# A hybrid encoder layer with expert gathers: a finer common order of the engines, a ninth gather slot, and a conv split of 21 to 10

**Trace summary.** One profiled execution on the slowest core, in us unless ns is written; L12 is line 12 of the kernel. 1 busy time (PEld: TensorE's weight loads), 2 busy tenths in 40 slices (PEclk: granted clock), 3 DMA queues, 4 the chain that ended last, 5 costly groups with the idle time before them and its releaser, 6 DMA issues.

```text
span 2828.9 us, 29825 instructions
## 1 busy us (share of the span) xinstructions
PE 1863.6 (66%) x10756; PEld 1263.9 (45%) x10756; DVE 1473.3 (52%) x4021; ACT 816.5 (29%) x1684; POOL 703.8 (25%) x650
## 2 busy tenths in 40 slices
PE   8998697468788776578776477758566733333333
PEld 6886486345566543246455356635354500000000
DVE  0544100355555566655545256667525577657764
ACT  1463601112335333452111136732612210000100
POOL 0000000123322221323322133222213344434442
PEclk9996798778889876789888788966688855555566
DMA  4221144789966786779997799898899999999997
GB/s 163 90 76 59 48 160 161 281 313 364 382 257 263 278 361 219 312 269 418 419 414 304 262 392 418 356 400 342 327 347 408 420 419 419 419 360 419 419 419 309
DMA packets 132562, 881.68 MB, mean 312 GB/s; under 512 B 14656, under 2 KB 21184, under 8 KB 30016
## 3 DMA queue, kind: packets, MB, share of 16 engines
q0 software_dynamic: 92880, 673.75, 59.2%
q1 hardware_dynamic: 24016, 170.32, 15.8%
q10 hardware_dynamic: 15520, 35.72, 3.9%
HBM read 859.75 MB, written 19.98 MB: 311 GB/s over the span
## 4 chain that ended last, share of the span: by engine, by line
PE 39%; DMA 33%; DVE 10%; issue 7%; ACT 7%; POOL 3%; ACTq 0%; SPq 0%; DVEq 0%; POOLq 0%
PE psum L554 17%; DMA uv<-in_exp_uv,idx 16%; PE psum L814 7%; PE psum L834 7%; DMA v<-in_exp_uv,idx 5%; DMA xs<-hx 4%; PE psum L561 3%; DVE uv L1434 3%; POOL uv L529 2%; DMA w<-in_exp_uv,idx 2%; DMA kT<-in_exp_uv,idx 2%; ACT L864 1%; PE psum L675 1%; DMA scs<-work 1%; ACT work L1111 1%
## 5 line engine op out<-in xcount | busy, mean ns | idle before, releaser
L529 POOL DMA_INDIRECT uv<-in_exp_uv,idx x482 | 522.3, 1084 | 1808.3 <-PE psum L814 1170.2
L1434 DVE CUSTOM_DVE_ANT_0 uv<-uv,xs 128x1024 f32<-128x1024 f32 x482 | 584.1, 1223 | 435.1 <-DMA uv<-in_exp_uv,idx 365.1
L814 PE MATMUL psum<-uv,wst 128*32 128x512 f32 x1928 | 467.9, 848 | 460.7 <-DVE wst L1416 391.0
L554 PE MATMUL psum<-xn,w 128*128 128x256 f32 (+1 forms) x3072 | 601.8, 357 | 12.5 <-DMA w<-in_wts 5.9
L554 PEld LDWEIGHTS psum<-xn,w 128*128 128x128 f32 x3072 | 522.2, 198 | 121.0 <-issue 56.4
L814 PEld LDWEIGHTS psum<-uv,wst 128*32 128x32 f32 x1928 | 81.8, 136 | 658.7 <-DVE wst L1416 449.3
L1090 ACT ACTIVATE small<-small 128x4 f32<-128x4 f32 x160 | 32.8, 205 | 960.7 <-DVE small L1434 959.8
L814 PE MATMUL psum<-v,wst 128*32 128x512 f32 x324 | 157.2, 876 | 53.0 <-DVE wst L1416 41.4
L834 PE MATMUL psum<-u,work 128*128 128x256 f32 x640 | 151.8, 399 | 42.9 <-issue 42.9
L834 PEld LDWEIGHTS psum<-u,work 128*128 128x128 f32 x640 | 128.0, 201 | 70.3 <-issue 50.6
L1111 ACT ACTIVATE work<-consts,cols 128x128 f32<-128x128 f32 x512 | 154.5, 393 | 5.3 <-PE psum L834 4.7
(11 more groups left out here) (182 smaller groups left out, 2494.4 us busy)
## 6 DMA issues: line engine op xcount, KB each, us to landing
w<-in_wts SPq DMA_DIRECT2D x144, 1024.0 KB, 9.1
xs<-hx ACTq DMA_DIRECT2D x20, 512.0 KB, 12.8
w<-in_caches SPq DMA_DIRECT2D x8, 1024.0 KB, 9.4
uv<-in_exp_uv,idx POOLq DMA_INDIRECT x482, 14.6
srch<-scs ACTq DMA_DIRECT2D x40, 128.0 KB, 7.6
scs<-work ACTq DMA_DIRECT2D x16, 256.0 KB, 7.7
u<-in_keys SPq DMA_DIRECT2D x3, 1024.0 KB, 8.9
hx<-y ACTq DMA_DIRECT2D x5, 512.0 KB, 7.7
```

The lines of the kernel that those rows point to most:

```text
L529: nc.gpsimd.indirect_dma_start(out=uv[SLOT[m]], out_offset=None, in_=exp_uv, in_offset=bass.IndirectOffsetOnAxis(ap=idx[k % IDX_RING][:, 4 ...
L554: last = nc.tensor.matmul(bank(n)[:, part * T:(part + 1) * T], wslot[position(n) % W_RING][:, k, part * P:(part + 1) * P], halves_of[part] ...
L814: last = nc.tensor.matmul(psum[32 * j:32 * j + 32, s, :], wst[k % 2][:, j, :], uv[SLOT[item_of(4 * k + j)]][:, D + s * 512:D + (s + 1) * 512],
L1434: nc.vector.tensor_tensor_reduce(row, row, xs[:, j, :], 1.0, 0.0, ALU.mult, ALU.add, a_dot[k % 2][:, j:j + 1]).then_inc(dots, 1)
```

**Starting point.**

| what | before |
|---|---|
| median of 3 runs | 2830.9 us |
| the profiled execution's own time | 2831.14 us |
| its span | 2828.9 us |
| busy: TensorE, VectorE, ScalarE, GpSimd | 66%, 52%, 29%, 25% |
| first gather issued | 522.9 us |
| DMA moved | 881.68 MB, 673.75 MB of it gathers |
| GB/s in slices of 70.7 us, 1 to 8 | 163 90 76 59 48 160 161 281 |
| 9 to 20 | 313 364 382 257 263 278 361 219 312 269 418 419 |
| 21 to 31 | 414 304 262 392 418 356 400 342 327 347 408 |
| 32 to 40 | 420 419 419 419 360 419 419 419 309 |

**Reference program.**

```python
def layer_forward(x, ...):
    xn = rms_norm(x, g_mix)
    q, k, v, c, gt = jnp.split(xn @ w_in, SPLITS, axis=-1)
    # q, k: per-head rms_norm; o: differential attention, per-head rms_norm
    attn_out = o @ w_attn_out
    conv_out, conv_state = conv_branch(c, hist, ...)     # GLU, causal depthwise conv (31 taps), LayerNorm, silu, @ w_conv_out
    ga, gc = jnp.split(jax.nn.sigmoid(gt + b_gate), 2, axis=-1)
    h = x + (ga * attn_out + gc * conv_out) @ w_out
    y = h + peer(rms_norm(h, g_ffn), w_pq, sub_keys, expert_u, expert_v)

def peer(xn, ...):                                       # 8 heads, 16 of 128 x 128 experts each
    q = (xt @ w_pq).reshape(PEER_BLOCK, PEER_HEADS, 2, D_KEY_HALF)
    s = jnp.einsum('thpd,hpkd->thpk', q, sub_keys)
    ts, ti = lax.top_k(s, 16)                            # then the best 16 of the 16 x 16 sums: idx
    g = jax.nn.softmax(best_s, axis=-1)
    act = jax.nn.gelu(jnp.einsum('thkd,td->thk', expert_u[idx], xt))
    return jnp.einsum('thk,thkd->td', g * act, expert_v[idx])
```

**Patch.** In the first group VectorE takes 21 of the 31 taps (15 before), so 10 diagonals and matmuls are left. Every weight block is issued in two halves and every conv chunk in three parts, with a payment (and so a place for gathers) after each. A ninth slot of 8 KB per partition takes gathers from the start; room for it comes from dropping `tail`, and from `gffn`, which is now loaded into the work space once in each group. The first gates block comes ahead of the norms that follow attention; gates and projections are blocks of their own in the order. In the first group head 0 is scored right after its own query block. The costs that are paid change with it.

```diff
-DVE_TAPS = (15, 7, 7)
+DVE_TAPS = (21, 7, 7)
+TAP_PARTS = 3
-ROWS = R_GFFN + D
+ROWS = R_GFFN
-COST_QK = (17, 17, 12)
-COST_V = (7, 7, 5)
+COST_CONV = (10, 10, 7)
-COST_MERGE = (14, 14, 9)
-COST_OUT = (7, 7, 4.5)
...
+    def block(name, g, i, cost):
+        for part in range(2):
+            do(name, g, i, part)
+            pay(cost / 2)
+
     for g in range(GROUPS):
         do("norm", g)
         pay(8)
         for j in range(DT):
-            do("glu", g, j)
             if j >= 1:
                 do("glu_out", g, j - 1)
-            pay(COST_GLU[g])
+            block("glu", g, j, COST_GLU[g])
         for s in range(12):
...
-            if s < 8:
-                do("qk", g, s)
-            else:
-                do("values", g, s - 8)
...
             if s < 8:
                 do("diags", g, s)
-                pay(COST_QK[g] / 2)
-                do("conv", g, s)
-            elif s == 8:
-                do("conv_end", g)
+                block("qk", g, s, COST_GLU[g])
+                for part in range(TAP_PARTS):
+                    do("conv", g, s, part)
+                    pay(COST_CONV[g] / TAP_PARTS)
+            else:
+                if s == 8:
+                    do("conv_end", g)
+                block("values", g, s - 8, COST_GLU[g])
             if 2 <= s < 10:
                 do("sums", g, s - 2)
-            pay(COST_QK[g] / 2 if s < 8 else COST_V[g])
...
+        block("gates", g, 0, COST_GLU[g])
         do("lnsum", g)
-        pay(5)
+        pay(2)
         for h in range(HEADS + 1):
             do("onorm", g, h)
             pay(COST_ONORM[g])
         do("lnsq", g)
-        pay(7)
+        pay(4)
         for j in range(DT + 1):
             if j < DT:
-                do("merge", g, j)
+                do("gates_out", g, j)
             if j >= 1:
                 do("merge_out", g, j - 1)
-            pay(COST_MERGE[g])
+            if j < DT:
+                block("project", g, j, COST_GLU[g])
+            if j + 1 < DT:
+                block("gates", g, j + 1, COST_GLU[g])
         for i in range(5):
-            if i < 4:
-                do("out", g, i)
             if i >= 1:
                 do("out_out", g, i - 1)
-            pay(COST_OUT[g])
+            if i < 4:
+                block("out", g, i, COST_GLU[g])
         do("rows", g)
         pay(6)
-        for h in range(PH + 3):
-            if h >= 3:
-                do("scores_out", g, h - 3)
-                weave.scored = PH * FIRST_TILE[g] + (h - 2 if h < PH + 2 else PH * NT[g])
+
+        def scored(h):
+            do("scores_out", g, h)
+            weave.scored = PH * FIRST_TILE[g] + (h + 1 if h < PH - 1 else PH * NT[g])
+
+        first = 0
+        if g == 0:
+            block("query", g, 0, 7)
+            do("query_out", g, 0)
+            do("scores", g, 0)
+            scored(0)
+            first = 1
+        for h in range(first, PH + 3):
+            if h - 3 >= first:
+                scored(h - 3)
+            if first <= h - 1 < PH:
+                do("query_out", g, h - 1)
             if h < PH:
-                do("query", g, h)
-            if 1 <= h < PH + 1:
-                do("query_out", g, h - 1)
-            if 2 <= h < PH + 2:
+                block("query", g, h, COST_GLU[g])
+            if first <= h - 2 < PH:
                 do("scores", g, h - 2)
-            pay(COST_OUT[g])
+            pay(1)
...
-FIRST_SLOTS = 8
+FIRST_SLOTS = 9
...
-    u_r, tail = sb("u", DT * U_T), sb("tail", DT * HIST)
+    u_r = sb("u", DT * U_T)
-    gffn = rows_t[:, R_GFFN:R_GFFN + D]
+    gffn = work[:, 0:D]
             if b == OUT + 2:
...
+                sp.dma_start(gffn, rows_d[:, R_GFFN:R_GFFN + D]).then_inc(gffn_in, 16)
...
-        def by_channel(n, g, halves_of, first=False):
+        def by_channel(n, g, part, rows_of, first=False):
...
-            for m in range(M):
+            for m in range(M * part // TAP_PARTS, M * (part + 1) // TAP_PARTS):
...
-            for k in range(DVE_TAPS[g]):
+            for k in range(DVE_TAPS[g] * part // TAP_PARTS, DVE_TAPS[g] * (part + 1) // TAP_PARTS):
```

More of the change, by code:

```diff
@@ L355, in encoder @@
     u = u_r[:, :].rearrange("p (c t) -> p c t", c=DT)
-    tails = tail[:, :].rearrange("p (c t) -> p c t", c=DT)
+    tails = v_r[:, 2048:2048 + DT * HIST].rearrange("p (c t) -> p c t", c=DT)
     kT = kT_r[:, :].rearrange("p (h t) -> p h t", h=HEADS)
@@ L423, in encoder @@
     spread_ps = psum[:, 7, 0:32].rearrange("p (j k c) -> p j k c", j=4, k=2)
-    keys_in, head_ready = sem("keys_in"), sem("head_ready")
+    keys_in, gffn_in, head_ready = sem("keys_in"), sem("gffn_in"), sem("head_ready")
     consts_in, hist_in, xT_in, x_in, xs_in = [sem(n) for n in ("consts_in", "hist_in", "xT_in", "x_in", "xs_in")]
@@ L459, in _ @@
         sp.dma_start(cols[:, :], cols_d).then_inc(consts_in, 16)
-        sp.dma_start(rows_t[:, :], rows_d).then_inc(consts_in, 16)
+        sp.dma_start(rows_t[:, :], rows_d[:, 0:ROWS]).then_inc(consts_in, 16)
         def load(at):
@@ L545, in begin, with by_token @@
                 pe.wait_ge(blk_act if emptied_by_act((n - 3) % BLOCKS) else blk_dve, emptied(n - 3))
-        def by_channel(n, g, halves_of, first=False):
+        def by_channel(n, g, part, rows_of, first=False):
             T = T_OF[g]
[L550 to L563, removed]
+            if part == 0:
+                begin(n)
+            for k in range(DT):
+                if first and part == 0:
+                    pe.wait_ge(xn_ready, DT * g + k + 1)
+                last = nc.tensor.matmul(bank(n)[:, part * T:(part + 1) * T], wslot[position(n) % W_RING][:, k, part * P:(part + 1) * P],
+                                        rows_of[:, k, :], start=(k == 0), stop=(k == DT - 1))
+            if part == 1:
+                last.then_inc(blk_ps, 1)
+        def by_token(n, g, part, rows_of):
+            if part == 0:
+                begin(n)
+            if NT[g] == 2:
+                steps = [(part, k) for k in range(DT)]
+            else:
+                steps = [(0, k) for k in range(DT // 2 * part, DT // 2 * (part + 1))]
+            for t, k in steps:
+                last = nc.tensor.matmul(bank(n)[:, t * 256:(t + 1) * 256], rows_of[:, k, t * P:(t + 1) * P], wslot[position(n) % W_RING][:, k, :],
+                                        start=(k == 0), stop=(k == DT - 1))
+            if part == 1:
+                last.then_inc(blk_ps, 1)
         def aux_free(a):
@@ L587, in glu @@
         @front.part
[L588 to L591, removed]
+        def glu(g, j, part):
+            by_channel(block_number(g, GLU + j), g, part, xn[g], first=(j == 0))
         @front.part
@@ L601, in qk, with values @@
         @front.part
[L602 to L605, removed]
+        def qk(g, i, part):
+            by_channel(block_number(g, QK + i), g, part, xn[g])
         @front.part
[L608 to L611, removed]
+        def values(g, i, part):
+            by_token(block_number(g, V + i), g, part, xn[g])
         def attend_streams(k):
@@ L739, in merge, with gates, project, out @@
         @front.part
[L740 to L744, removed]
-            if j == 0:
-                pe.wait_ge(o_ready, HEADS * (g + 1))
-                pe.wait_ge(y_ready, DT * (g + 1))
-            by_channel(n + 1, g, (q_o[g], y[g]))
+        def gates(g, j, part):
+            by_channel(block_number(g, MERGE + 2 * j), g, part, xn[g])
+        @front.part
+        def project(g, j, part):
+            if j == 0:
+                if part == 0:
+                    pe.wait_ge(o_ready, HEADS * (g + 1))
+                else:
+                    pe.wait_ge(y_ready, DT * (g + 1))
+            by_channel(block_number(g, MERGE + 2 * j + 1), g, part, (q_o[g], y[g])[part])
         @front.part
[L751 to L754, removed]
+        def out(g, i, part):
+            if i == 0 and part == 0:
                 pe.wait_ge(m_ready, DT * (g + 1))
-            by_token(n, g, m_of[g])
+            by_token(block_number(g, OUT + i), g, part, m_of[g])
         @front.part
@@ L770, in query @@
         @front.part
[L771 to L774, removed]
+        def query(g, h, part):
+            if h == 0 and part == 0:
                 pe.wait_ge(x2T_done, tile_of(g, NT[g] - 1) + 1)
-            by_channel(n, g, (xn[g], xn[g]))
+            by_channel(block_number(g, PQ + h), g, part, xn[g])
         @front.part
@@ L818, in conv @@
         @front.part
-        def conv(g, j):
+        def conv(g, j, part):
             T, M = T_OF[g], chunks(g)
-            if j == 0:
+            if j == 0 and part == 0:
                 if g == LIVE:
@@ L834, in conv @@
                 nc.tensor.matmul(conv_sum[:, 0:T], diag[d % DIAGS], src, start=(m == 0), stop=(m == M - 1)).then_inc(diag_used, 1)
-            nc.tensor.matmul(conv_sum[:, 511:512], ones, ones[:, 0:1], start=True, stop=True).then_inc(conv_ps, 1)
+            if part == TAP_PARTS - 1:
```

(20 more changed lines are left out.)

**Estimate beforehand.** The prediction took the stream of 640 expert gathers, which cannot start before the first group is routed, to set the end. It summed 2831 - 35 - 60 + 20 to about 2755 us, range 2680 to 2825 us.

**After the run.** Faster: a run takes 0.85% less time than it did.

The change is a little faster: 2806.45 us median (2804.04 to 2808.35) against 2832.06 us, a ratio of 0.9915 with a 95% interval of 0.9894 to 0.9936. The direction was forecast and the time lies in the range, but the gain is 26 us where 76 us were forecast.

What follows compares the result with a forecast made beforehand.

Steps and rivals of the forecast that it cites:

- a ninth slot and shorter pieces between gathers: Fronts of groups 1 and 2: less waiting between gather queue, VectorE and TensorE, about 60 us off.
- The prediction's own rival: In-order engines wait more often, the ninth slot only queues longer, tail gathers eat the gain: 2850 us; slower had chance 0.11.
- The forecast of 35 us for the first group: First group: fewer conv matmuls, gates block ahead of the norms and early scoring of head 0, together 35 us off.
- Fewer conv matmuls take 21 us off the first group: First group's conv, paced by TensorE: six fewer matmuls per step, 2.6 us each step, 21 us over eight steps.
- The gates block ahead of the norms takes 7 us out of the merge stretch: First group's merge stretch: moving the gates block ahead takes one block of 6.9 us out, 7 us.
- Scoring the first head early brings the first gather 15 us forward, 8 of them to the end: First group: head 0 scored after one query block instead of three, first gather some 15 us sooner, 8 counted.
- Fewer payments leave gathers to the tail and cost 20 us: Paid costs in group 1 fall from 592.5 to 555.5, 16 gathers fewer: up to 39 us more at the tail, 20 counted.

**Why the prediction was wrong, and where it was right.**

**What set the measured time.** The whole gain equals that of one part: 21 taps instead of 15 on VectorE in the first group, alone in the kernel before, gave 2813 us (ratio 0.9923, 0.9899 to 0.9946; the whole change 0.9915, 0.9894 to 0.9936), and the change without it took 2831 us, no less than before. The rest of the change held gains too, but gave them back, mainly at one place: the loop that routes a group. A payment is a place in the common order at which gathers and searches may be issued, and the change put payments between a query block and the scores of an earlier head. Putting them behind the scores, with the same sum of payments and no early scoring, took the time from 2797 to 2758 us. Those 40 us are the main cause of a gain of 26 instead of 76 us. The first group's eight query copies show the loss: from first to last they took 115 us before, 160 us with the change, 144 us without the early scoring, and 114 us with the payments behind the scores as well.

**The step that failed.** The prediction took 60 us off for a ninth slot and shorter pieces between gathers. It counted every new place for gathers as a gain and put at nothing what such a place costs where a round trip hangs on it. The slot and the pieces gave 31 us, and the places in the routing loop cost 40 us. The prediction's own rival, that the engines wait for each other more often in a finer order, was the mechanism; it had a small chance and no term in the sum. That the time still lies in the range of 2680 to 2825 us is little merit: the range is 145 us wide, and errors of both signs met in it. Nor do the 2758 us of the last kernel confirm the 2755 us of the forecast, as most of its terms came out otherwise.

**How the loop loses them.** The chain of the changed kernel in the routing stretch, in order of time (start us, us, what); scs is the scores' round trip through memory, a store and then the load srch<-scs; L1372 to L1412 is the search of a head, L819 the matmuls that spread its result, L572 half a query block, L805 the scores and L1084 their copy:

```profile
534.76 7.72 DMA scs<-work
542.50 3.54 DMA srch<-scs
546.06 0.50 DVE srch L1372 x2
...
553.57 0.75 DVE srch L1412 x2
554.84 0.61 PE psum L819 x32
555.46 5.04 PE psum L572 x16
560.50 0.91 PE psum L805 x8
561.42 0.61 ACT work L1084
562.12 9.67 DMA scs<-work
571.81 4.84 DMA srch<-scs
576.67 0.50 DVE srch L1372 x2
...
584.18 0.74 DVE srch L1412 x2
585.46 0.61 PE psum L819 x32
```

Each head goes round one closed circle: store, load, search, spread, and only then the rest of a query block (5.04 us) and the scores (0.91 us) that the next store needs. From spread to spread it takes 30.6 us. With the payment behind the scores, and no early scoring, the same chain reads (the search is L1375 to L1415 here, the spread L822, the copy L1087, a dot product L1459):

```profile
522.51 7.26 DMA scs<-work
529.79 7.17 DMA srch<-scs
...
544.48 0.74 DVE srch L1415 x2
545.75 0.66 PE psum L822 x32
546.69 1.13 DVE uv L1459
547.98 0.59 ACT work L1087
548.66 2.00 DMA scs<-work
550.68 2.01 DMA srch<-scs
552.72 0.50 DVE srch L1375 x2
...
560.22 0.75 DVE srch L1415 x2
```

Here the scores of the next head stand ahead of the spread on TensorE and are done when it ends; between the spread and the next store stand a dot product on VectorE and the copy of those scores. From the end of one search to that of the next it takes 15.7 us. Some 10.5 us of the difference to 30.6 us are the store and the load, which took 4.0 us together here and 14.5 us there; the rest is the work between. How much of that is order and how much is traffic was not tested apart, and this kernel has a slow pair too, at 522.51 us. TensorE's waits at the spread, in the routing stretch of the changed kernel, of the one without early scoring, and then of this one (us in total, times, longest), fall to less than half:

```profile
PE psum L819 <- DVEq L1421: 44.9, 3, 20.6
```

```profile
PE psum L821 <- DVEq L1423: 50.8, 3, 20.3
```

```profile
PE psum L822 <- DVEq L1424: 20.1, 3, 10.8
```

The Trainium skill, in "PSUM — Partial Sum Buffer", section "Engine vs sequencer instructions", says that matmuls start and complete in program order; the rows of the changed kernel agree, as the scores at 560.50 us come only behind the spread at 554.84 us that waited for VectorE.

**Point by point.** (The forecast of 35 us for the first group added 21, 7 and 8 us, which make 36.)

- *Fewer conv matmuls take 21 us off the first group.* Right in mechanism and size: the conv matmuls of a step fell from 6.91 to 4.32 us, TensorE stayed the pacer, and undoing the taps cost 24 us at the end.
- *The gates block ahead of the norms takes 7 us out of the merge stretch.* Wrong, and this was to be read from the order: TensorE ran that block before, too, from 322 us on, while it waited for the normed conv output, which let it go on at 330 us; the merge stretch that begins there has 15 of the 16 blocks (x480 at 32 a block), and 14.5 after the change (x464). Taking it there again gains nothing (the merge stretch fell by 2 us), and ahead of the norms it holds them up. With the block put back the last normed head came 4 us sooner, and the kernel took 2798 instead of 2806 us.
- *Scoring the first head early brings the first gather 15 us forward, 8 of them to the end.* The first gather did come 14 us sooner by this (33.8 us in all, 20 of them from the front, by the first query copy). But the first head's 16 gathers need the other heads behind them, and those became later. Without the early scoring the kernel took 2797 us, so it gained nothing and perhaps cost 9 us.
- *A ninth slot and shorter pieces take 60 us off.* Too much by about half, before the loss in the routing loop: eight slots instead of nine cost 23 us, whole blocks and chunks 8 us, together 31 us. The shorter pieces shortened the second group's GLU and conv stretch by 22 us (319 to 297 us), but 14 us of that did not reach the end: they lost 4.5 us while the first group was routed and 8 us in the third group's front. The 936 us that the estimate of 60 us leaned on were the waits of the gathers into one tile; with the others GpSimd waited 1046 us for TensorE, and 1004 us after the change.
- *Fewer payments leave gathers to the tail and cost 20 us.* Wrong in sign. The tail did become longer by 32 us, but with the payments of the second group restored the kernel took 2822 instead of 2806 us, since a gather costs an estimated 3.7 us inside the front (62 us for 17 of them) and 2.6 us in the tail (591 us for 227). I had priced the tail and not the front.

Undone one at a time, the parts make 24 + 23 + 15 + 8 - 9 - 8 - 40 = 13 us of gain where 26 us were measured. The 13 us between are not accounted for; each run's time has an interval of 4 to 9 us to either side, the last value was measured with the early scoring undone, and parts need not add. The early scoring (9 us), the place of the gates block (8 us) and the shorter pieces (8 us) are not clear of the noise by themselves, as the intervals of their runs overlap that of the whole change.

**What to carry to other kernels.**

When engines walk one common order, each piece that waits for a round trip (store, load, search) should stand behind everything that starts the next round; a new place for other work is only free where nothing behind it feeds the circle. Here it cost 40 us of 2797 us. A lead won before the bound stream starts reached the end here (24 us of the conv), while a lead that started the stream's first item alone (14 us) did not. And before work is moved between an overlapped stage and a tail, price it in both: here an estimated 3.7 us against 2.6 us for one gather.

**What the runs showed of the hardware.**

The round trip of a head's scores was slow where the DMA moved much else and quick where it did not. With the changed order the 256 KB stores in the chain took 7.72 and 9.67 us and the loads behind them 3.54 and 4.84 us; with the payments behind the scores the pair at 548.66 us took 2.00 and 2.01 us, and the pair at 522.51 us 7.26 and 7.17 us. What the DMA moved meanwhile, in 40 slices of 462 to 652 us of the changed kernel, and then of 464 to 607 us with the payments behind the scores:

```profile
GB/s 3 0 273 31 31 220 211 397 421 419 428 416 419 426 421 419 423 74 0 3 228 407 419 354 1 0 0 259 397 419 116 0 76 409 425 429 421 423 418 65
```

```profile
GB/s 0 0 199 94 213 80 250 156 164 164 235 209 250 424 417 426 417 422 429 410 420 424 291 36 79 277 351 415 406 132 330 431 423 420 388 406 441 414 431 426
```

The two slow stores ran in slices of 407 to 423 GB/s (the 16th and 17th, the 22nd and 23rd), the quick pair in those of 36 and 79 GB/s (the 24th and 25th), the slow pair of the same kernel in those of 410 to 429 GB/s (the 17th to the 21st). No run changed the traffic alone, so the link is read from these rows and not tested. The Trainium skill, in "DMA: Bandwidth & Descriptors", section "Anatomy of one DMA — SWDGE (gpsimd) path", gives a fixed part of about 2.0 us and the bytes over 436 GB/s for DMAs that GpSimd issues, by which we estimate 2.6 us for 256 KB and 2.3 us for 128 KB. ScalarE issued these, and the quick pair took a little less; the two slow stores took four to five times as long as the quick one. Such a transfer is best priced from the trace of the stretch that it will run in.
